# Stick-breaking attention and convolution on eight cores: the V product gated straight from two PSUM banks, projection tiles through one

## What was changed

The V product of a pair of slots now goes to one of two PSUM banks in turn. VectorE reads it there and gates it, with no copy by ScalarE between, and TensorE may write a bank again when VectorE has gated the product before the last. The bank for the second V product is one of the two that the projection tiles had, so all of these tiles now go through one bank: each waits until ScalarE has emptied the tile before.

```diff
-NPV = 4
+NPV = 2
...
-        pvs = [uview(94208 + i * 1024, 256, F32) for i in range(2)] + \
-            [R2[:, WTCAP + 2048 + i * 512: WTCAP + 2048 + (i + 1) * 512].bitcast(F32) for i in range(2)]
-        pv = po[0]
-        pj = [po[2][:, :], po[3][:, :]]
+        pv = [po[0], po[2]]
+        pj = po[3][:, :]
...
 # TensorE, projection tile
-                                    if len(done) >= 2:
-                                        bank_wait(e, done[-2])
-                                    pe_gemm(e, (s, kind, tc, t4), pj[len(done) % 2], wt, hT3, t4)
+                                    if done:
+                                        bank_wait(e, done[-1])
+                                    pe_gemm(e, (s, kind, tc, t4), pj, wt, hT3, t4)
...
 # TensorE, V product
-                        if gu >= 1:
-                            e.wait_ge(s_pvc, gu)
+                        if gu >= NPV:
+                            e.wait_ge(s_gate, gu - NPV + 1)
...
-                                ins = e.matmul(out=pv[hh * 64:(hh + 1) * 64, 0:nq],
+                                ins = e.matmul(out=pv[u % NPV][hh * 64:(hh + 1) * 64, 0:nq],
...
 # ScalarE
-                def act_pv(n):
-                    for u in SUPER.get(n, []):
-                        gu = s * NSUP + u
-                        e.wait_ge(s_pv, gu + 1)
-                        if gu >= NPV:
-                            e.wait_ge(s_gate, gu - NPV + 1)
-                        e.activation(out=pvs[u % NPV], in_=pv[:, 0:256], func=AF.Copy).then_inc(s_pvc, 1)
...
-                                pacc = pj[nt % 2]
-                                nt += 1
+                                pacc = pj
...
-                    act_pv(n)
...
 # VectorE
                 def dve_gate(n):
                     for u in SUPER.get(n, []):
                         c, qb = SLOTS[2 * u]
-                        e.wait_ge(s_pvc, s * NSUP + u + 1)
+                        e.wait_ge(s_pv, s * NSUP + u + 1)
                         e.wait_ge(s_evA, EVA[s, "z", c, qb // 4])
                         e.tensor_tensor(out=vrev3[:, qb:qb + 2, c * 128:(c + 1) * 128],
-                                        in0=pvs[u % NPV].rearrange("p (b t) -> p b t", b=2),
+                                        in0=pv[u % NPV][:, 0:256].rearrange("p (b t) -> p b t", b=2),
                                         in1=szT[c % 2][:, qb * 128:(qb + 2) * 128].rearrange("p (b t) -> p b t", b=2),
                                         op=ALU.mult).then_inc(s_gate, 1)
```

More of the change, by code:

```diff
@@ L380, in build_program @@
         s_spl = [sem("s_spl%d" % i) for i in range(NSP)]
-        s_pvc = sem("s_pvc")
         s_gt = [sem("s_gt%d" % i) for i in range(5)]
@@ L867, in act_prog @@
                     act_proj("qkz"[gi], 0, t4, PP[i % 4])
-                nt = 0
-                def act_pv(n):
-                    for u in SUPER.get(n, []):
-                        gu = s * NSUP + u
-                        e.wait_ge(s_pv, gu + 1)
-                        if gu >= NPV:
-                            e.wait_ge(s_gate, gu - NPV + 1)
-                        e.activation(out=pvs[u % NPV], in_=pv[:, 0:256], func=AF.Copy).then_inc(s_pvc, 1)
-                for n in range(N_END):
-                    if n >= NSL:
-                        act_pv(n)
-                        continue
+                for n in range(NSL):
                     g = s * NSL + n
```

## What the kernel has to compute

```python
h = x @ w_in                                   # x: (16, 2048, 1024), w_in: (1024, 9216)
q, k, v, z_sb, c_val, c_gate, z_cv, g_sb, g_cv = jnp.split(h, SPLIT_POINTS, axis=-1)
# per 128-query block, 16 heads of 64, strictly causal:
logits = jnp.einsum('bqhd,bkhd->bhqk', qf * scale, kf)
log_not_beta = jnp.where(mask, jax.nn.log_sigmoid(-logits), 0.0)
later = lax.cumsum(log_not_beta, axis=3, reverse=True) - log_not_beta
weights = jnp.where(mask, jnp.exp(jax.nn.log_sigmoid(logits) + later), 0.0)
o_sb = jnp.einsum('bhqk,bkhd->bqhd', weights, vf)
y_sb = (o_sb * jax.nn.silu(z_sb)) @ w_sb_proj
# beside it: a gated depthwise convolution with a layer norm, y_cv
merged = jax.nn.sigmoid(g_sb) * y_sb + jax.nn.sigmoid(g_cv) * y_cv
return _layer_norm(DEEPNORM_ALPHA * x + merged @ w_out, ln_g, ln_b)
```

## Baseline

| | |
|---|---|
| time, median of 3 runs | 2682.06 us (2680.11 to 2860.98) |
| the profiled execution | 2682.69 us, span of the slowest core 2681.0 us |
| cores | 2654.2 to 2681.0 us, granted clock 0.893 to 0.903 |
| busy share of the span | TensorE 75%, VectorE 78%, GpSimd 66%, ScalarE 45% |
| window 270 to 350 us (attention) | VectorE busy 80.00 of 80.00 us, TensorE 58.96, GpSimd 63.82, ScalarE 48.59, DMA share 0.94 |
| window 1800 to 2180 us (attention, second sequence) | VectorE busy 353.55 of 380.00 us, TensorE 262.86, DMA share 0.78 |

### Profiler output for the unedited kernel

How to read it: one execution, slowest core, us unless ns; L and a number is a source line. 1 busy time by engine, 2 the same in 40 slices (tenths; PEclk the granted TensorE clock), 3 DMA queues, 4 the chain that set the end, 5 groups by cost and what they waited for, 6 DMA issues and landing times.

```text
span 2681.0 us, 40442 instructions; the slowest of 8 cores (2654.2 to 2681.0 us)
## 1 busy us (share of the span) xinstructions
PE 2014.9 (75%) x11517; PEld 949.5 (35%) x11720; DVE 2100.8 (78%) x1472; ACT 1203.5 (45%) x1707; POOL 1782.4 (66%) x1257
## 2 busy tenths in 40 slices
PE   4977767766776997669939777777677769956896
PEld 4433333333333443224414333333333334422342
DVE  4569999989996554648873899999899945556588
ACT  1655556645653233422236655555555613334122
POOL 1557887768775567527843778887778737674477
PEclk9988888878887998889969989988888989979898
DMA  5557997788776543565574678786888854444653
GB/s 120 103 83 139 154 146 122 133 142 139 123 149 122 90 92 57 115 190 155 165 191 71 118 131 156 144 143 119 134 140 147 159 93 76 98 77 104 196 184 123
DMA packets 764731, 344.67 MB, mean 129 GB/s; under 512 B 683076, under 2 KB 724036, under 8 KB 764518
## 3 DMA queue, kind: packets, MB, share of 16 engines
q1 hardware_dynamic: 621286, 258.18, 44.7%
q0 software_dynamic: 124800, 50.34, 16.6%
q10 hardware_dynamic: 18432, 33.56, 3.9%
HBM read 182.59 MB, written 58.72 MB: 90 GB/s over the span
## 4 chain that ended last, share of the span: by engine, by line
PE 48%; DVE 14%; issue 12%; DMA 8%; ACT 6%; SPq 6%; POOL 3%; POOLq 2%; DVEq 0%; ACTq 0%
PE po L631 13%; PE lg L631 11%; DVE U L1055 11%; DMA R<-U 5%; PE lg L796 4%; PE po L674 4%; SPq L487 3%; ACT U L889 3%; PE po L813 3%; PE po L740 3%; PE lg L704 3%; POOL U L562 2%; PE lg L770 2%; PE po L770 2%; SPq L467 2%
## 5 line engine op out<-in xcount | busy, mean ns | idle before, releaser
L1055 DVE TENSOR_TENSOR_SCAN U<-U,po 128x1536 f32<-128x1536 f32 (+15 forms) x512 | 1194.6, 2395 | 72.5 <-ACT U L889 72.3
L562 POOL TENSOR_TENSOR U<-U 128x1536 bf16<-128x1536 f32 (+15 forms) x512 | 1025.1, 2012 | 277.6 <-DVE U L1055 246.8
L889 ACT ACTIVATE U<-lg 128x1024 f32<-128x1024 f32 (+3 forms) x640 | 545.0, 899 | 44.9 <-POOL U L562 21.6
L631 PE MATMUL po<-hT,wsA 128*128 128x512 bf16 x1766 | 460.5, 411 | 33.2 <-ACT sg L952 15.9
L740 PE MATMUL po<-R 128*64 128x256 bf16 (+1 forms) x2304 | 180.5, 313 | 240.4 <-DMA R<-U 220.8
L631 PE MATMUL lg<-hT,wsA 128*128 128x512 bf16 x1215 | 287.1, 389 | 67.7 <-ACT sg L952 56.6
L704 PE MATMUL lg<-U 64*128 64x512 bf16 (+3 forms) x1280 | 224.0, 374 | 145.6 <-ACT U L889 142.6
L631 PEld LDWEIGHTS po<-hT,wsA 128*128 128x128 bf16 x1824 | 177.4, 104 | 262.7 <-issue 104.8
L631 PE MATMUL po<-hT,U 128*128 128x512 bf16 x971 | 254.3, 408 | 9.8 <-issue 9.4
L740 PEld LDWEIGHTS po<-R 128*64 128x64 bf16 x2304 | 149.4, 128 | 267.9 <-issue 266.5
L631 PEld LDWEIGHTS lg<-hT,wsA 128*128 128x128 bf16 x1248 | 122.9, 100 | 228.7 <-issue 95.7
(11 more groups left out here) (108 smaller groups left out, 2658.5 us busy)
## 6 DMA issues: line engine op xcount, KB each, us to landing
U<-x SPq DMA_DIRECT2D x64, 512.0 KB, 7.5
U<-gates SPq DMA_DIRECT2D x64, 512.0 KB, 4.0
wsA<-w_in POOLq DMA_DIRECT2D x96, 256.0 KB, 6.2
gates<-sg ACTq DMA_DIRECT2D x64, 256.0 KB, 3.3
gates<-R ACTq DMA_DIRECT2D x64, 256.0 KB, 3.2
y<-U SPq DMA_DIRECT2D x32, 512.0 KB, 6.3
U<-w_in POOLq DMA_DIRECT2D x8, 1024.0 KB, 11.7
R<-U SPq DMA_TRANSPOSE x512, 3.9
```

The lines of the kernel that those rows point to most:

```text
L562: e.tensor_tensor(out=wb[2 * n + hh], in0=PiX[n][:, hh, 0:L], in1=PiX[n][:, hh, 1:L + 1], op=ALU.subtract).then_inc(s_sub, 1)
L631: ins = e.matmul(out=acc, lhsT=wt[:, kc, :], rhs=rhs3[:, kc, t4 * 512:(t4 + 1) * 512], start=(kc == 0), stop=(kc == NCH - 1))
L889: e.activation(out=PiX[n][:, :, 1 + p_ * 512: 1 + p_ * 512 + m], in_=lg[nqk % 2][:, :].rearrange("p (h k) -> p h k", h=2)[:, :, 0:m], func ...
L1055: e.tensor_tensor_scan(out=PiX[n][:, hh, 1:L + 1], data0=PiX[n][:, hh, 1:L + 1], data1=zb, initial=1.0, op0=ALU.mult, op1=ALU.max).then_in ...
```

## Forecast, written ahead of the run

VectorE was taken to bound the kernel in the first attention stage. Shorter gates free about 120 us, of which 55 to 60 per cent, 70 us, comes through: 2682 - 70 = 2612 us, range 2570 to 2668.

## Timing with the edit

Change in run time: +3.2%.

| | before | after |
|---|---|---|
| median of the runs | 2681.09 us (2670.83 to 2860.98) | 2866.15 us (2760.12 to 2957.44) |
| ratio to before | | 1.0315, 95% interval 1.0287 to 1.0343 |
| core 0: span, granted clock | 2681.0 us, 0.896 | 2738.3 us, 0.894 |

The change made the kernel 3.15% slower.

What follows compares the result with a forecast made beforehand.

Steps and rivals of the forecast that it cites:

- The gate becomes short: VectorE's gate, first operand in PSUM: about 0.43 us always, removing 50 us per 51 gates, about 120 us for all 128.
- More than half of that arrives in the time: Whole kernel: 55 to 60 per cent of the 120 us of VectorE comes through, 70 us.
- a VectorE that is busy 551 of 560 us as the one limit: First attention stage, 190 to 750 us: VectorE bounds the kernel, scans 479.2 us and gates 71.6 us.
- A tile in one bank costs TensorE 5 to 8 us per head pair: Projection tiles: each waits for the previous tile's copy, 0.60 us plus hand-overs; 5 to 8 us per head, 16 heads.
- TensorE's waiting absorbs most of it: TensorE before its V product: most of the added tile delay is taken from the 95.8 us kind of waiting.
- The other tiles: Projection tiles outside the four z tiles: mostly a logit product lies between two and hides nearly all the wait.
- A V product seldom waits for the gate two products before it: TensorE's V product, two behind its gate, should seldom wait for it; no time was given.
- The way to the other side: Single bank stalls TensorE about 1 us on each of 304 tiles, 300 us against 120; 2740 us; slower by over 2%: 0.06.

## Afterwards

### Why the prediction was wrong

The forecast was 2612 us, 2.6% faster; the kernel became 3.15% slower (ratio 1.0315, 1.0287 to 1.0343). The main cause is the shared projection bank, above all at the four z tiles that stand in a row at the front of each head pair. With the shared bank put alone into the kernel before, the ratio was 1.0488; with only the z tiles sharing a bank, 1.0355; and with the z tiles of the changed kernel given back two banks, 1.0013.

**The gate becomes short: right.** The forecast took 0.43 us for every gate once its first operand lay in PSUM, because a gate with both operands in SBUF that began under a GpSimd subtraction ended with it, after 3.42 us. All 128 gates of the changed kernel took 0.396 to 0.426 us, the longest of before took 6.815. On core 0 the gates' busy time fell from 160.6 to 51.4 us, 109 us where about 120 were counted from a stretch in which the gates were dearer than on average (1.40 us each against 1.25). This agrees with the Trainium skill, SBUF — State Buffer, section "SBUF: two separate sides": a VectorE instruction with two SBUF inputs and a GpSimd one that reads SBUF share a pair of ports, and whichever starts first holds it for its whole length.

**More than half of that arrives in the time: wrong.** The forecast counted 70 of 120 us. With only the gate's operand moved to PSUM in the kernel before, all banks, copies and waits kept, the ratio was 0.9891 (0.9850 to 0.9933), 29 us. On that kernel's core 0 the gates gave back 109.6 us, and VectorE's idle time before its scans rose from 72.5 to 135.1 us and before gates from 29.2 to 35.8. That leaves 40 us between the two traced runs (2681.0 and 2638.7 us of span), some 11 more than the ratio gives, as the traced run of the kernel before was a long one (core 0 took 2666 us on average in 15 others). The step that failed was to read a VectorE that is busy 551 of 560 us as the one limit. Its time also held the gates' waits for GpSimd, and the scans were just behind the sigmoids: freed, VectorE came to them sooner and waited. What holds the sigmoids (TensorE's order of work, the transposes, or the buffers that GpSimd frees) was not taken apart.

**A tile in one bank costs TensorE 5 to 8 us per head pair: right for the waits, too little for the delay.** TensorE's waits for ScalarE's copies before the attention's projection tiles rose on core 0 from about 6 to 115 us (67.8 before z tiles, 47.1 before the others), 6.8 us for each of the 16 pairs. But in the z run the matmuls became slower as well, and the forecast had no term for that. In 14 of the 16 pairs a V product follows the four z tiles at once; from the first z tile to that V product core 0 took 12.6 to 17.6 us in the changed kernel, 15.3 on average, and 7.6 to 8.8 us, 7.8 on average, before. With the waits of one bank and every matmul at full speed it is 11.3 us, as the kernel before with only its z tiles in one bank shows. So of the 7.5 us by which a z run grew, about 4 are slower matmuls: the granted clock over it was 0.52 to 0.87 in all 14, and 1.00 in 12 of the 14 before.

**TensorE's waiting absorbs most of it: wrong, and this turned the sign.** The forecast took most of the delay out of the time in which TensorE waits before its V products. That wait did shrink, from 240.4 to 169.8 us in the attention stages. But the 109 us of new waits are not spread over the stage. 62 of them (67.8 less 6.0) fall on the z runs, where TensorE's queue holds two V products and the next slot's logits right behind the four tiles. At the front that was compared VectorE had finished its scans: it stood 4.94 us for the V product and 5.09 us for the sigmoids of the next slot. Slack in other parts of the pair can't pay for that. On core 0 VectorE's idle time rose by 82 us before gates and 89 us before scans, less 109 us of gates: 61 us, against 57 us of span.

**The other tiles.** A logit product between tiles hides their hand-over well, though not wholly. All tiles in one bank cost 1.0488 and the z tiles 1.0355, which leaves 1.3 points, some 36 us, for 240 tiles; each ratio is known to about half a point. The changed kernel with its z tiles in two banks (1.0013) stands 1.2 points above the gate alone (0.9891), so the small gain of the gate is used up there. The other tiles are one reason, with 46 us of TensorE's waits before them on core 0. Another is in its z runs: they still took 10.0 us on average against 7.8, with 18.7 us of waits in all before V products for the last z copies and a granted clock below 0.9 in 10 of 14. What each of these costs was not measured.

**A V product seldom waits for the gate two products before it: right.** No wait of TensorE for a gate shows in the changed kernel. With one V bank in place of two, and the tiles in two banks, it was 57.8 us, and the kernel took 2696.2 us.

**The way to the other side, as the forecast named it,** was a single bank that stalls TensorE about 1 us at each of 304 tiles, with 2740 us as its time. The bank was the cause, and the changed kernel took about 2763 us; but the loss is concentrated at 64 tiles and not spread evenly over the 304.

**A wait that was not the cause.** The trace of the changed kernel shows GpSimd 8.87 us idle at a weight load that waits for the last z tile. With that load issued one slot later GpSimd's waits there in 560 us of attention fell from 65.5 to 6.4 us and the ratio stayed 1.0315.

### What to carry to other kernels

When a buffer is taken away from a producer, look for the place where its items stand back to back with nothing between them, and for what stands behind them on the same in-order queue: here 64 of 304 tiles, put into one bank alone, made nearly three quarters of the cost, and a mean over all would not have shown it. An engine that is busy 98% of a stage may still be worth only a quarter of what it is relieved of; take from the gain what its partners need, and try the relief alone, with everything else kept, before paying for it with another resource. The gain and the cost of a change that trades a buffer for a shorter instruction should be measured as two kernels: here they were -1.1% and +4.9%.

### What the runs showed of the hardware that was not expected

Tiles behind short rests of TensorE were slower, beyond the wait itself. At the front of the changed kernel the first z tile took 1.90 us for its eight matmuls, and then, after rests of 2.12 and 0.84 us, the next two took 2.79 and 3.57 us. The granted clock of these stretches is the third number from the end (window: us; busy us of TensorE's matmuls and weight loads, VectorE, ScalarE and GpSimd; granted clock, DMA share, GB/s):
```profile
246.00:250.00 4.00, 2.17 (x10) 0.83 (x10) 4.00 (x2) 3.21 (x5) 3.29 (x2) 1.00 0.16 33
250.00:254.00 4.00, 2.79 (x8) 0.87 (x8) 4.00 (x2) 0.91 (x2) 2.06 (x1) 0.66 0.69 131
254.00:258.00 4.00, 3.57 (x8) 1.02 (x8) 2.34 (x1) 0.25 (x1) 0.00 (x0) 0.50 0.00 0
258.00:261.00 3.00, 2.30 (x21) 1.41 (x24) 0.00 (x0) 0.87 (x2) 0.07 (x1) 0.98 0.00 0
```
At 0.50 TensorE runs at 1.2 GHz of its 2.4, and a tile costs 3.57 us in place of 1.89. With all tiles in one bank, in the changed kernel and in the kernel before with its old gate, the granted clock was below 0.9 over all 14 z runs that a V product follows at once. With only the z tiles in one bank, where the three waits of a z run are the same, it fell in 6 of 14, and in the kernel before in 2. So the rests within the z run do not decide it alone, and what else does was not taken apart. Most of the z run's growth in the kernel with only its z tiles in one bank (12.7 us on average against 7.8) is the waits; in the changed kernel about half is the clock. Over the whole of core 0 the granted clock hardly differs (0.896 and 0.894): what changed is where it is low.

The gate from SBUF also became dearer when the timing around it shifted: the half of the gates that read the first pair of copy buffers averaged 1.97 us before and 2.34 and 2.41 us in the two kernels with the old gate and a shared bank, while the other half fell from 0.54 to 0.43 and 0.45 us. All 128 together went from 160.6 to 177.6 and 182.7 us. How long such a gate takes depends on when it meets GpSimd, and moved here with the schedule of another engine.
